# A two-request encoder layer: weight slabs of one 128-row chunk by 1024 columns, and a second selection over 112 sums

## The chip, the cores and the metric

The kernel runs on one core of one Trainium2 chip. The metric is the device time of one execution in microseconds (us). TensorE is called PE here (its weight loads PEld), VectorE DVE, ScalarE ACT, GpSimd POOL and SyncE SP.

## What is computed

Two requests of 256 tokens (width 2048) go through one encoder layer with shared float32 weights. Cut to what matters:

```python
def encoder_layer(x, ...):
    h = rms_norm(x, g_mix)
    proj = h @ w_in                                  # 2048 x 10240
    qa, ka, va, qb, kb, vb, ga, gb = split(proj)
    ...                                              # norms, rotations, two attentions: oa, ob
    merged = sigmoid(ga) * (oa @ w_br_a) + sigmoid(gb) * (ob @ w_br_b)
    x = x + merged @ w_out
    return x + peer(rms_norm(x, g_ffn), w_pq, sub_keys, u_emb, v_emb)

def peer(h, w_pq, sub_keys, u_emb, v_emb):
    q = (h @ w_pq).reshape(t, 8, 2, 128)
    s = einsum('thcd,hcnd->thcn', q, sub_keys)       # 8 heads, 2 key sets, 128 keys
    v1, i1 = top_k(s[:, :, 0], 16)
    v2, i2 = top_k(s[:, :, 1], 16)
    cand = v1[..., :, None] + v2[..., None, :]       # 16 x 16 sums of each head
    cv, ci = top_k(cand.reshape(t, 8, 256), 16)      # the second selection
    e = i1[ci // 16] * 128 + i2[ci % 16]
    g = softmax(cv)
    return sum over e of g * gelu(u_emb[e] . h) * v_emb[e]
```

## The kernel before

All instructions are written out by hand per engine; the engines meet by counting semaphores. Each request goes through the same phases in order, and at a phase's end every engine drains and waits for the others (`enter`, `leave`, L239 to L246): normalise, qkv projection, attention, gate projection, branch (oa and ob times their weights), out projection, normalise, pq projection, and the selection of the experts. Behind the second request come the two table phases, twice: products with `u_emb` and with `v_emb` for the second request's experts as dense blocks.

**Weight slabs.** In the projection phases the weights come in slabs of 512 KB: 128 partitions by two 128-row chunks by 512 columns (`w`, L137, a ring of 4). SP issues each load when the low part of the slab four places earlier has been made (`load`, L254 to L257). ACT rounds a slab to `w_hi` (`split_hi`, L331 to L334) as soon as PE has done the slab two places earlier; DVE makes the rest `w_lo` (`split_lo`, L705 to L708); both have two buffers. PE then runs three parts, `w_hi` with the high and the low half of the activations, and `w_lo` with the high half (`slab`, L1168 to L1190): 12 matmuls of 512 columns in the "rows" form (qkv, out) or 24 of 256 columns in the "columns" form (gate, branch, pq). A column tile of 512 columns is 8 slabs into two PSUM banks, and two such pairs of banks take turns (`stream`, L1192 to L1200). A finished tile is copied out while the next one runs: by ACT in qkv (L508), gate (L564) and pq (L607), by DVE in branch (`gated` L920 to L926, `summed` L928, `merged_lo` L932, with ACT's `merged_out` L570 between them) and out (`residual` L958). The last tile of a phase is copied out behind the last matmul.

**Beside it, in the second request** DVE works through gathered rows of `u_emb` for the first request's experts (`turn`, L710 to L723; POOL gathers a row with an indirect DMA, L316): `turns(r, m)` does so for r = 1 only, about one row for every two slabs.

**The selection.** For each block of 128 tokens DVE runs `top16` (L982 to L996) over the 16 rows of 128 scores, in five passes (maximum of eight, their places, replacing them, again maximum and places). Then it adds all 16 x 16 pairs of values (`cand`, L1000 to L1003), runs `top16` over the 8 rows of 256 sums (L1005), and turns the places back into pairs of keys (L1010 to L1028: quotient and remainder by 16, a comparison with 0 to 15, a product, a sum). In the first request nothing runs beside it. In the second, `beside` (L731) puts 64 slabs of the first `u_emb` table phase between its steps: DVE makes their low parts and takes three rows for every four of them, and PE transposes each slab and multiplies it (L1217, L1230).

## Time and profile before

| | us |
|---|---|
| Median of 3 runs | 3834.93 |
| Lowest and highest of them | 3808.77 and 3835.82 |
| The profiled execution | 3826.8 |
| Its span in the trace | 3825.0 |

The profiled execution lies between the lowest run and the median; 1.8 us of it lie outside the span. All durations below are from that one execution. Busy times of PE are unions of matmuls that overlap in the pipeline, so busy time divided by their number is what one adds, and the mean duration of one is longer.

### The profile page before, as it was taken

What the parts mean: (1) busy time and instruction counts of PE and PEld (TensorE: products, weight loads), DVE (VectorE), ACT (ScalarE), POOL (GpSimd) and SP (SyncE); (2) the same over time, 40 slices, a digit from 0 to 9 for tenths busy, and PEclk for the clock granted to TensorE, in tenths of its full rate; (3) what the DMA queues carried; (4) which work ended last, traced back from release to release, by engine and by line L of the source; (5) the groups of instructions that cost most, each with busy time, mean ns of one, the idle gap of its engine ahead of it and who ended that gap; (6) DMA issues with size and microseconds to landing.
All of it is one profiled execution on the core that took longest, in us unless ns stands there. A gap on an engine that the chain in (4) does not pass through costs nothing.

```text
span 3825.0 us, 56576 instructions
## 1 busy us (share of the span) xinstructions
PE 3377.2 (88%) x21532; PEld 3042.0 (80%) x21534; DVE 3005.6 (79%) x3611; ACT 1414.4 (37%) x1966; POOL 700.9 (18%) x516
## 2 busy tenths in 40 slices
PE   8997999890898648989888899999998899999997
PEld 6875998790677538987888899987777899997776
DVE  4664445549799887898789999988887899998887
ACT  4544443440444313433433233334443233334443
POOL 0000000000222442222211112212222222223221
PEclk9999999995899869999899999999999999999998
DMA  6660655551798888999878877869999999999998
GB/s 203 195 181 18 182 178 201 175 177 55 274 345 320 306 298 325 366 359 370 307 274 290 295 261 280 290 234 374 373 372 396 376 400 407 397 408 367 374 365 313
DMA packets 297048, 1116.76 MB, mean 292 GB/s; under 512 B 25424, under 2 KB 25808, under 8 KB 227792
## 3 DMA queue, kind: packets, MB, share of 16 engines
q1 hardware_dynamic: 208640, 528.55, 40.0%
q0 software_dynamic: 73728, 536.90, 36.3%
q10 hardware_dynamic: 14544, 49.58, 3.4%
q8 instruction: 75, 1.23, 0.1%
q14 instruction: 61, 0.50, 0.0%
HBM read 1096.06 MB, written 18.87 MB: 291 GB/s over the span
## 4 chain that ended last, share of the span: by engine, by line
PE 59%; DVE 24%; DMA 10%; ACT 4%; issue 3%; DVEq 1%; ACTq 0%; SPq 0%; PEldq 0%
PE ps L1186 16%; PE ps L1182 14%; PE ps L1230 12%; PE ps L1424 8%; DVE rows L717 7%; DMA w<-v_emb 6%; PE ps L1217 4%; DVE w_lo L707 3%; DVE w_lo L727 2%; ACT w_hi L334 2%; DVE acc L722 1%; PE ps L1268 1%; DMA coefs<-weights 1%; DMA w<-w_in 1%; PE ps L1306 1%
## 5 line engine op out<-in xcount | busy, mean ns | idle before, releaser
L707 DVE TENSOR_TENSOR w_lo<-w,w_hi 128x1024 fp32r<-128x1024 f32 x752 | 917.6, 1224 | 562.6 <-ACT w_hi L334 560.0
L334 ACT ACTIVATE w_hi<-w 128x1024 fp32r<-128x1024 f32 x752 | 796.7, 1061 | 1246.4 <-PE ps L1186 377.8
L316 POOL DMA_INDIRECT rows<-u_emb,eidx x256 | 374.4, 1463 | 2072.5 <-DVE dots L717 1146.9
L722 DVE SCALAR_TENSOR_TENSOR acc<-rows,coef,acc 128x2048 f32<-128x2048 f32 x256 | 600.1, 2344 | 1.2 <-DMA rows<-v_emb,eidx 1.2
L717 DVE CUSTOM_DVE_ANT_0 rows<-rows,h 128x2048 f32<-128x2048 f32 x256 | 582.5, 2282 | 1.9 <-ACTq L246 1.9
L316 POOL DMA_INDIRECT rows<-v_emb,eidx x256 | 326.3, 1275 | 1016.5 <-DVE acc L722 985.5
L387 ACT ACTIVATE w_hi<-ps 128x1024 fp32r<-128x1024 f32 x256 | 263.0, 1028 | 481.2 <-PE ps L1217 477.0
L727 DVE TENSOR_TENSOR w_lo<-ps,w_hi 128x1024 fp32r<-128x1024 f32 x256 | 311.7, 1217 | 45.5 <-ACT w_hi L387 44.9
L1230 PE MATMUL ps<-ht_hi,w_lo 128*128 128x256 f32 x2048 | 294.3, 287 | 44.4 <-DVE w_lo L727 44.2
L1230 PE MATMUL ps<-ht_hi,w_hi 128*128 128x256 f32 x2048 | 308.6, 293 | 2.4 <-ACT w_hi L387 2.4
L1230 PEld LDWEIGHTS ps<-ht_hi,w_lo 128*128 128x128 f32 x2048 | 265.4, 193 | 52.8 <-DVE w_lo L727 52.3
L1182 PE MATMUL ps<-w_hi,ht_hi 128*128 128x512 f32 x1024 | 280.7, 397 | 21.2 <-ACT w_hi L334 21.2
L1424 PE MATMUL ps<-w_hi,c_hi 128*128 128x512 f32 x1024 | 280.3, 396 | 20.0 <-ACT c_hi L660 11.8
L1182 PE MATMUL ps<-w_lo,ht_hi 128*128 128x512 f32 x1024 | 278.7, 394 | 21.1 <-DVE w_lo L707 21.0
L1424 PE MATMUL ps<-w_hi,c_lo 128*128 128x512 f32 x1024 | 283.7, 399 | 8.3 <-DVE c_lo L1141 3.3
L1230 PE MATMUL ps<-ht_lo,w_hi 128*128 128x256 f32 x2048 | 288.3, 284 | 0.0
L1217 PE MATMUL ps<-ident,w 128*128 128x128 f32 x2048 | 271.8, 277 | 9.0 <-ACTq L246 7.1
L1182 PE MATMUL ps<-w_hi,ht_lo 128*128 128x512 f32 x1024 | 278.6, 395 | 0.0
L1424 PE MATMUL ps<-w_lo,c_hi 128*128 128x512 f32 x1024 | 276.6, 392 | 0.0
L1230 PEld LDWEIGHTS ps<-ht_lo,w_hi 128*128 128x128 f32 x2048 | 264.8, 193 | 0.0
L1230 PEld LDWEIGHTS ps<-ht_hi,w_hi 128*128 128x128 f32 x2048 | 262.3, 191 | 2.9 <-ACT w_hi L387 2.8
L1424 PEld LDWEIGHTS ps<-w_hi,c_hi 128*128 128x128 f32 x1024 | 190.9, 189 | 71.7 <-ACT c_hi L660 16.8
(179 smaller groups left out, 4423.8 us busy)
## 6 DMA issues: line engine op xcount, KB each, us to landing
w<-w_in SPq DMA_DIRECT2D x320, 512.0 KB, 3.7
w<-u_emb SPq DMA_DIRECT2D x256, 512.0 KB, 7.3
w<-v_emb SPq DMA_DIRECT2D x256, 512.0 KB, 8.2
w<-w_out SPq DMA_DIRECT2D x64, 512.0 KB, 5.8
w<-w_pq SPq DMA_DIRECT2D x64, 512.0 KB, 5.9
w<-w_br_b SPq DMA_DIRECT2D x32, 512.0 KB, 5.1
w<-w_br_a SPq DMA_DIRECT2D x16, 512.0 KB, 4.4
weights<-stash ACTq DMA_DIRECT2D x32, 256.0 KB, 5.7
```

Of the source, the lines that this page charges most:

```text
L316: pool.indirect_dma_start(rows[:, n_ % ROWS, :], None, emb, bass.IndirectOffsetOnAxis(ap=eidx[:, t, c:c + 1], axis=0)).then_inc(row_in[n_ ...
L334: act.activation(w_hi[:, j % 2, :, :], w[:, j % RING, :, :], ACT.Copy).then_inc(hi_ready, 1)
L387: act.activation(w_hi[:, j % 2, :, :], ps[:, 2 * (j % 2):2 * (j % 2) + 2, :], ACT.Copy).then_inc(hi_ready, 1)
L707: dve.tensor_tensor(w_lo[:, j % 2, :, :], w[:, j % RING, :, :], w_hi[:, j % 2, :, :].bitcast(F32), ALU.subtract).then_inc(lo_ready, 1)
L717: dve.tensor_tensor_reduce(out=row, in0=row, in1=h2[0][:, t, :], scale=1.0, scalar=0.0, op0=ALU.mult, op1=ALU.add, accum_out=dots[:, t, c: ...
L722: dve.scalar_tensor_tensor(acc[:, t, :], row, coef[:, t, c:c + 1], acc[:, t, :], ALU.mult, ALU.add).then_inc(used, 1)
L727: dve.tensor_tensor(w_lo[:, j % 2, :, :], ps[:, 2 * (j % 2):2 * (j % 2) + 2, :], w_hi[:, j % 2, :, :].bitcast(F32), ALU.subtract).then_inc ...
L1182: ins = pe.matmul(ps[:, b0 + t, :], other[:, k, t * P:(t + 1) * P], wt[:, j % 2, kk, :], start=start, stop=stop)
L1186: ins = pe.matmul(ps[:, b0 + q // 2, (q % 2) * TOK:(q % 2 + 1) * TOK], wt[:, j % 2, kk, q * P:(q + 1) * P], other[:, k, :], start=start an ...
L1217: ins = pe.transpose(ps[:, 2 * (j % 2) + k // 4, k % 4 * P:(k % 4 + 1) * P], w[:, j % RING, k // 4, k % 4 * P:(k % 4 + 1) * P], ident[:, :])
L1230: ins = pe.matmul(ps[:, 4 + par, 0:TOK], wt[:, c, k // 4, k % 4 * P:(k % 4 + 1) * P], other[:, 8 * c + k, :], start=(c == 0 and part == 0 ...
L1424: ins = pe.matmul(ps[:, 4 * t + 2 * c + k, :], cf[:, b % 2, t * P:(t + 1) * P], wt[:, j % 2, k, :], start=False, stop=True, skip_group_che ...
```

## The change

Three things are changed. First, a slab is one 128-row chunk by 1024 columns (still 512 KB), so a group of 1024 columns is 16 slabs into four open PSUM banks, and the two halves of PSUM take turns. All loops over slabs, the counting of finished tiles (`acc_free`) and the places at which tiles are copied out follow from that: two copies of 1024 elements after the slabs 2 and 3 of the next group, and two behind a phase's last slab. The loops of ACT, and of DVE and SP in qkv, are written out. Second, the column tiles of qkv are taken in another order, so that 1024 neighbouring columns make a slab (one group takes two tiles that are apart). Third, the second selection runs over 112 sums of a head in place of 256: 4 x 16 and 12 x 4, with the place decoded accordingly.

```diff
-BR_A, BR_SLABS = 2, 6
+BR_A, BR_SLABS = 4, 12
+WIDE = SK * CT
+ACC0 = 4
+FULL, STUB = 4, 4
+N_FULL = FULL * TOPK
+N_CAND = N_FULL + (TOPK - FULL) * STUB
...
-TILE_ORDER = (0, 3, 1, 4, 2, 5, 9, 10, 11, 6, 7, 8)
+PAIR_COLUMN = (0, 2, 4, 9, 6, 7)
+PAIR_KEYS = ((0, 0), (0, 1), (1, 1))
+SPLIT_PAIR, SPLIT_STEP = 4, 5
...
-                sp.dma_start(w[:, slot, :, :], src).then_inc(w_loaded[slot], 16)
+                sp.dma_start(w[:, slot, :, :].rearrange("p h c -> p (h c)"), src).then_inc(w_loaded[slot], 16)
...
-                    for c in range(2):
-                        for j in range(SPC):
-                            g_ = i * (2 * SPC) + (ph["g0"] + SPC * c + j)
-                            n0 = i * (2 * CT) + (col0 + c * CT) if tiles is None else tiles(i, c)
-                            load(view[j, :, :, bass.ds(n0, CT)], j % RING, g_)
+                    for j in range(KC):
+                        load(view[j, :, bass.ds(n0, WIDE)], j % RING, i * KC + (ph["g0"] + j))
...
+                def out(i, half):
+                    act.wait_ge(slab_done, ph["g0"] + KC * (i + 1) + 2)
+                    evacuate(2 * i + half, 4 * (i % 2) + 2 * half).then_inc(acc_free, 1)
+
+                for i in range(ph["pairs"]):
+                    for j in range(KC):
+                        split_hi(ph["g0"] + KC * i + j, j)
+                        if i and j in (2, 3):
+                            out(i - 1, j - 2)
+                        if j < SPC:
+                            beside(i, j)
+                for half in range(2):
+                    out(ph["pairs"] - 1, half)
...
-                for ct in range(4):
+                for ct in range(2):
                     for k in range(BR_SLABS):
                         gg = ph["branch"]["g0"] + BR_SLABS * ct + k
                         split_lo(gg, gg % RING)
                         turns(r, 0 if k % 3 == 2 else 1)
-                        if k == 1 and ct:
-                            gated(ct - 1, 1)
-                        if k == 2 and ct:
-                            summed(ct - 1)
-                        if k == 4:
+                        if ct and k in (0, 1):
+                            gated(k, 1)
+                            summed(k)
+                        if ct and k in (3, 4):
+                            merged_lo(k - 3)
+                        if k in (6, 7):
                             if ct:
-                                merged_lo(ct - 1)
-                                dve.wait_ge(m1_free, 4 * r + ct)
-                            gated(ct, 0)
-                gated(3, 1)
-                summed(3)
+                                dve.wait_ge(m1_free, 4 * r + k - 5)
+                            gated(2 * ct + k - 6, 0)
+                for ct in (2, 3):
+                    gated(ct, 1)
+                    summed(ct)
+                merged_lo(2)
                 merged_lo(3)
...
-                    own.after(dve, dve.tensor_tensor(
-                        cand[:, :, :].rearrange("p h (a b) -> p h a b", a=TOPK),
-                        pairs_v[:, :, 0, :].unsqueeze(3).to_broadcast([P, PH, TOPK, TOPK]),
-                        pairs_v[:, :, 1, :].unsqueeze(2).to_broadcast([P, PH, TOPK, TOPK]), ALU.add))
+                    for a0, na, nb, c0 in ((0, FULL, TOPK, 0), (FULL, TOPK - FULL, STUB, N_FULL)):
+                        ins = dve.tensor_tensor(
+                            cand[:, :, c0:c0 + na * nb].rearrange("p h (a b) -> p h a b", a=na),
+                            pairs_v[:, :, 0, a0:a0 + na].unsqueeze(3).to_broadcast([P, PH, na, nb]),
+                            pairs_v[:, :, 1, 0:nb].unsqueeze(2).to_broadcast([P, PH, na, nb]), ALU.add)
+                    own.after(dve, ins)
...
-                    for kk in range(SK):
-                        k = ks + kk
-                        start = first and part == 0 and kk == 0
-                        stop = last and part == 2 and kk == SK - 1
-                        if form == "rows":
-                            for t in range(NT):
-                                ins = pe.matmul(ps[:, b0 + t, :], other[:, k, t * P:(t + 1) * P], wt[:, j % 2, kk, :],
+                    start, stop = first and part == 0, last and part == 2
+                    if form == "rows":
+                        for t in range(NT):
+                            for half in range(2):
+                                ins = pe.matmul(ps[:, b0 + 2 * half + t, :], other[:, k, t * P:(t + 1) * P], wt[:, j % 2, half, :],
                                                 start=start, stop=stop)
```

The out phase's `residual(2)` and the pq phase's third copy (`pq_out(2)`) move behind the last slab in the same way. In pq the 16 transposes of the keys go into the banks of the first half of PSUM, and wait for its copies.

On DVE, the first block of the first request's selection reads like this before, from the sums to the first decoded place (`cand` are the sums, `cv` and `ci` the chosen values and places, `gsel` the weights, `cpart` and `cpf` the decoded place):

```order
L1001 TENSOR_TENSOR cand<-topv 128x2048
L992 MAX cv<-cand 128x8 x8
L993 MAX_INDEX ci<-cv,cand 128x8 x8
L994 MATCH_REPLACE cand<-cv,cand 128x256 x8
L995 MAX cv<-cand 128x8 x8
L996 MAX_INDEX ci<-cv,cand 128x8 x8
L1007 TENSOR_TENSOR gsel_60<-cv 128x128
L1015 TENSOR_SCALAR cpart<-ci 128x128
L1018 CAST cpf<-cpart 128x128
```

and the same place now:

```order
L1010 TENSOR_TENSOR cand<-topv 128x8x64
L1010 TENSOR_TENSOR cand<-topv 128x8x48
L1000 MAX cv<-cand 128x8 x8
L1001 MAX_INDEX ci<-cv,cand 128x8 x8
L1002 MATCH_REPLACE cand<-cv,cand 128x112 x8
L1003 MAX cv<-cand 128x8 x8
L1004 MAX_INDEX ci<-cv,cand 128x8 x8
L1017 TENSOR_TENSOR gsel_60<-cv 128x128
L1025 TENSOR_SCALAR cpart_104<-ci 128x128
L1026 TENSOR_SCALAR cpart_104<-ci 128x128
L1027 CAST cpf_105<-cpart_104 128x256
L1028 SCALAR_TENSOR_TENSOR cpf<-cpf_105 128x128
```

The 40 steps over sums are as many as before, on 112 elements in place of 256. The sums take two instructions, and the first key's place four in place of two; the second key's place, further on, takes six in place of two (two TENSOR_SCALAR, two CAST, a SCALAR_TENSOR_TENSOR and a TENSOR_TENSOR).

On DVE, the end of the first request's branch phase reads like this before (`m_75` and `m_76` are the gated products of the two sides, `w_lo` the slabs' low parts, `x_71` the residual of the next phase):

```order
L923 TENSOR_TENSOR m_75<-ps,sg 128x1024
L707 TENSOR_TENSOR w_lo<-w,w_hi 128x1024
L923 TENSOR_TENSOR m_76<-ps,sg 128x1024
L930 TENSOR_TENSOR m_75<-m_75,m_76 128x1024
L934 TENSOR_TENSOR ht_lo<-m_75,ht_hi 128x1024
L707 TENSOR_TENSOR w_lo<-w,w_hi 128x1024 x12
```

and now:

```order
L927 TENSOR_TENSOR m_75<-ps,sg 128x1024
L715 TENSOR_TENSOR w_lo<-w,w_hi 128x1024 x4
L927 TENSOR_TENSOR m_76<-ps,sg 128x1024
L935 TENSOR_TENSOR m_75<-m_75,m_76 128x1024
L927 TENSOR_TENSOR m_76<-ps,sg 128x1024
L935 TENSOR_TENSOR m_75<-m_75,m_76 128x1024
L939 TENSOR_TENSOR ht_lo<-m_75,ht_hi 128x1024 x2
L715 TENSOR_TENSOR w_lo<-w,w_hi 128x1024 x19
```

Behind the last slab's low part stand six instructions in place of three, and the slabs of the next phase come behind them.

On ACT, the end of the first request's gate phase, with the branch phase's first slabs behind it, reads like this before (`sg` are the gates):

```order
L334 ACTIVATE w_hi<-w 128x1024
L361 REGISTER_ALU
L361 COMPARE_AND_BRANCH
L564 ACTIVATE sg<-ps 128x1024
L334 ACTIVATE w_hi<-w 128x1024 x10
```

and now:

```order
L568 ACTIVATE sg<-ps 128x1024
L346 ACTIVATE w_hi<-w 128x1024
L568 ACTIVATE sg<-ps 128x1024
L346 ACTIVATE w_hi<-w 128x1024 x12
L568 ACTIVATE sg<-ps 128x1024 x2
L346 ACTIVATE w_hi<-w 128x1024 x15
```

Two copies stand between the last slab of the phase and the first of the next in place of one, and two with one slab between them early in each group, in place of one in every eight slabs.

## Rows read from the trace of the kernel before

**Rows 1.** The page's head: span of the profiled execution

```profile
span 3825.0 us, 56576 instructions
```

**Rows 2.** By stage: us, length, busy PE, PEld, DVE, ACT, POOL (count), clock, DMA, GB/s

```profile
25.00:296.00 271.00, 266.56 (x1152) 219.38 (x1152) 159.55 (x266) 132.77 (x249) 0.00 (x0) 0.98 0.63 186
380.00:568.00 188.00, 185.82 (x1536) 185.62 (x1536) 78.34 (x64) 76.11 (x74) 0.00 (x0) 0.99 0.61 179
568.00:645.00 77.00, 69.46 (x577) 69.29 (x577) 47.78 (x41) 29.69 (x30) 0.00 (x0) 0.98 0.52 168
856.00:971.00 115.00, 0.17 (x2) 0.00 (x0) 106.98 (x415) 7.99 (x10) 3.89 (x4) 0.52 0.17 64
1640.00:1728.00 88.00, 73.48 (x577) 71.44 (x578) 81.82 (x73) 29.73 (x29) 23.16 (x16) 0.94 0.92 346
1945.00:2226.00 281.00, 247.89 (x1998) 241.55 (x1999) 273.16 (x561) 81.06 (x99) 43.11 (x46) 0.98 0.81 284
```

**Rows 3.** Groups of PE's matmuls by line (x count, busy us, mean ns, idle before)

```profile
L1182 PE MATMUL ps<-w_hi,ht_hi 128*128 128x512 f32 x1024 | 280.7, 397 | 21.2 <-ACT w_hi L334 21.2
L1424 PE MATMUL ps<-w_hi,c_hi 128*128 128x512 f32 x1024 | 280.3, 396 | 20.0 <-ACT c_hi L660 11.8 <-ACT c_hi L663 4.8 <-ACT w_hi L334 3.3
```

**Rows 4.** Groups of DVE's selection steps by line and shape

```profile
L993 DVE FIND_INDEX8 topi<-topv,s 128x8 uint32<-128x128 f32 x64 | 16.8, 284 | 0.0
L994 DVE MATCH_REPLACE8 s<-topv,s 128x128 f32<-128x128 f32 x64 | 16.8, 276 | 0.0
L992 DVE MAX8 topv<-s 128x8 f32<-128x128 f32 x64 | 13.0, 277 | 20.0 <-ACT s L619 19.9
L993 DVE FIND_INDEX8 ci<-cv,cand 128x8 uint32<-128x256 f32 x32 | 12.7, 416 | 0.0
L994 DVE MATCH_REPLACE8 cand<-cv,cand 128x256 f32<-128x256 f32 x32 | 12.7, 408 | 0.0
L992 DVE MAX8 cv<-cand 128x8 f32<-128x256 f32 x32 | 11.0, 409 | 0.1
L1001 DVE TENSOR_TENSOR cand<-topv 128x2048 f32<-128x2048 f32 x4 | 9.3, 2322 | 0.1
L1018 DVE CAST cpf<-cpart 128x128 f32<-128x128 uint32 x8 | 1.8, 227 | 0.3
L999 DVE CAST topf<-topi 128x256 f32<-128x256 uint32 x4 | 1.2, 289 | 0.1
```

**Rows 5.** PE's group that waits, in the second request's selection, 1945 to 2226 us

```profile
L1230 PE MATMUL ps<-ht_hi,w_lo 128*128 128x256 f32 x496 | 74.3, 294 | 30.1 <-DVE w_lo L727 29.9
```

**Rows 6.** Timeline at the ends of the first request's gate and branch phases (start, us)

```profile
565.93 1.02 ACT L564 ACTIVATE sg<-ps 128x1024 f32<-128x1024 f32 x1 [4.70 <-PE ps L1186]
...
568.40 1.19 PE L1186 MATMUL ps<-ot_hi,w_hi 128*128 128x256 f32 x8 [2.51 <-ACT w_hi L334]
...
637.78 1.23 DVE L923 TENSOR_TENSOR m<-ps,sg 128x1024 f32<-128x1024 f32 x1 [2.73 <-PE ps L1186]
...
644.89 1.22 PE L1182 MATMUL ps<-w_hi,ht_hi 128*128 128x512 f32 x2 [7.14 <-ACT w_hi L334]
```

**Rows 7.** PE's granted clock behind those two ends (columns as in the stage table)

```profile
568.40:572.40 4.00, 4.00 (x33) 4.00 (x34) 2.35 (x2) 1.60 (x2) 0.00 (x0) 1.00 0.32 104
644.90:648.90 4.00, 4.00 (x10) 3.13 (x11) 2.36 (x2) 0.88 (x1) 0.00 (x0) 0.50 0.96 406
```

**Rows 8.** SP's DMA queue in two stretches, 385 to 560 and 2940 to 3400 us

```profile
q1 hardware_dynamic: 16470, 31.74, 62.4%
...
q1 hardware_dynamic: 16988, 61.86, 33.9%
```

**Rows 9.** Waits in the second request, 980 to 1937 us (us, times, longest)

```profile
ACT w_hi L334 <- DMA w<-w_in: 27.8, 17, 3.4
...
PE ps L1182 <- ACT w_hi L334: 11.2, 6, 7.1
...
PE ps L1186 <- ACT w_hi L334: 10.7, 7, 2.8
```

More of the change, by code:

```diff
@@ L571, in merged_out @@
                     act.wait_ge(merged, 4 * r + ct + 1)
[L572 to L573 removed]
+                    act.activation(ht_hi[:, 4 * ct:4 * ct + 4, :], m1[:, 4 * (ct % 2):4 * (ct % 2) + 4, :], ACT.Copy).then_inc(merged_hi, 1)
+                for ct in range(2):
                     for k in range(BR_SLABS):
@@ L1164, in _, with slab @@
             pe.sem_inc(slab_done, 2)
-            pe.sem_inc(acc_free, 2)
+            pe.sem_inc(acc_free, ACC0)
             pe.sem_inc(a_free, 2)
-            def slab(g_, j, ks, form, lhs, b0, first, last):
+            def slab(g_, j, k, form, lhs, b0, first, last):
                 hi, lo = lhs
@@ L1192, in stream, with pair @@
             def stream(ph, form):
-                def pair(i):
-                    for c in range(2):
-                        pe.wait_ge(acc_free, i * 2 + (ph["a0"] + c + 1))
-                        for j in range(SPC):
-                            slab(i * (2 * SPC) + (ph["g0"] + SPC * c + j), j, SK * j, form, (ht_hi, ht_lo), 2 * c,
-                                 j == 0, j == SPC - 1)
-                with pe.Fori(0, ph["pairs"]) as i:
-                    pair(i)
+                def pair(i, par):
+                    pe.wait_ge(acc_free, i * 4 + (ph["a0"] + 2 * par + 2))
+                    for j in range(KC):
+                        slab(i * (2 * KC) + (ph["g0"] + KC * par + j), j, j, form, (ht_hi, ht_lo), 4 * par, j == 0, j == KC - 1)
+                if ph["pairs"] > 2:
+                    with pe.Fori(0, ph["pairs"] // 2) as i:
+                        for par in range(2):
+                            pair(i, par)
+                else:
+                    for par in range(2):
+                        pair(0, par)
             def normalise(k, src):
@@ L1354, in _ @@
                 gg = ph["branch"]["g0"]
-                for ct in range(4):
+                for ct in range(2):
                     for side, (k0, ns) in enumerate(((0, BR_A), (4, BR_SLABS - BR_A))):
-                        if ct >= 2:
-                            pe.wait_ge(acc_free, 2 + ph["branch"]["a0"] + 2 * (ct - 2) + side + 1)
+                        if ct:
+                            pe.wait_ge(acc_free, ACC0 + ph["branch"]["a0"] + 2 * side + 2)
                         for j in range(ns):
-                            slab(gg, gg, k0 + SK * j, "columns", (ot_hi, ot_lo), 4 * (ct % 2) + 2 * side, j == 0, j == ns - 1)
+                            slab(gg, gg, k0 + j, "columns", (ot_hi, ot_lo), 4 * side, j == 0, j == ns - 1)
                             gg += 1
```

174 lines of the change are left out of this document (84 added, 90 removed).

## The prediction

> **What bounds the kernel now.** I read the page's head first: the span is 3825.0 us [rows 1], and the execution's own time 3826.8 us, so 1.8 us lie outside it. Then I read the busy time by stage [rows 2], because the change touches every projection phase and the selection, and these have different limits. In the first request's qkv phase PE is busy 266.6 of 271 us, in its gate phase 185.8 of 188, while DVE is busy 78 and ACT 76 of those 188: PE bounds the projections, and the stream of weights hides behind it. In the branch phase PE is busy 69.5 of 77 us; the rest is mostly its end, where the last tile is still copied, summed and split. In the first request's selection (856 to 971 us) PE does nothing for 115 us and DVE is busy 107: a serial chain on DVE, with no cover. In the second request's selection DVE is busy 273.2 of 281 us and PE 247.9: DVE bounds it, with PE close behind. In the second request's branch phase, too, DVE leads (81.8 of 88 us, PE 73.5), because it takes gathered rows there.
>
> So an edit pays in PE's own time of a slab, in DVE's time in the two selections, or at the ends of phases. What it saves of transfers or of ACT in mid-phase is covered.
>
> **PE's own time of a slab.** The number and shape of matmuls stay: 12 of 512 columns or 24 of 256. Only their order changes. In the rows form two matmuls in a row now have the same stationary operand (the loop over `half` inside that over `t`). The trace of before shows such pairs already: the v_emb loop (L1422 to L1424) uses each stationary operand for two matmuls in a row, has as many of them, and takes 280.3 us for 1024, against 280.7 us for 1024 at L1182, where every one has its own [rows 3]. I cost it at 0.
>
> The Trainium skill ("TensorE: Matmul & The Clock Gate", in Part 3, "What overlaps and what doesn't") says that a weight load overlaps a running matmul only if they use different row groups, so that a load that can be dropped would be time won. Here it does not speak for a gain: PEld is busy 219 us inside PE's 267 us of the qkv phase [rows 2], and the two lines above cost the same.
>
> **The second selection.** DVE's three kinds of steps take 277, 284 and 276 ns on 128 elements and 409, 416 and 408 ns on 256 [rows 4]: 132 ns for 128 elements more, 1.03 ns for one. From 256 to 112 elements that is 148.5 ns for each step; a block has 40 steps (5 passes, 8 heads): -5.94 us. The sums now have 512 and 384 elements in place of 2048. The 2048 took 2322 ns; with 1.03 ns for an element the parts take 0.74 and 0.61: -0.97 us. The decoding grows by two instructions for the first key and four for the second. A cast of 128 takes 227 ns and one of 256 takes 289 [rows 4]; with 227 for an integer step and 289 for the others the additions are 0.58 and 1.10 us, and some 0.04 us for each of six further waits between dependent steps, 0.2 together (the idle time of the eight casts, 0.3 us, says so): +1.9 us. A block saves 5.0 us, a request (two blocks) 10.0 us.
>
> In the first request all of it is on the path: -10.0 us. In the second, DVE is the bound, and PE waits 29.9 us for low parts there [rows 5], so most of it is gained too; but the sums' passes shrink to where PE's own pace of a slab (247.9 us for 64 slabs, 3.9 us each) is late next. Bounds 0 and -10; I take -8, near the upper one, because PE has 33 us of idle time to give.
>
> **The ends of phases.** Two tiles now wait for the last slab instead of one. At gate's end ACT's copy takes 1.02 us and the next phase's first matmul comes 2.51 us after the last [rows 6]; one more copy makes it 1.02 us later. The same goes for qkv and pq: 3 x 1.02 us in a request. The out phase ends with one more sum on DVE, 1.23 us like the gated product [rows 6]. The branch phase's end runs `gated`, `summed`, ACT's copy, `merged_lo` before, in a gap of 7.14 us [rows 6]; now it is twice the first two (4.9 us), then ACT's copy beside the first low part, then the second: 7.4 in place of 4.7 us, +2.7. In the first request that makes 3.1 + 1.2 + 2.7 = +7.0 us. In the second request's branch phase DVE is the bound, its work is the same, only later in the phase, so that end costs nothing there: 3.1 + 1.2 = +4.3 us. Within the first request's second half of the branch phase a gated product and a sum now stand ahead of a low part twice: three steps of 1.23 us, 3.7 us, where PE takes 69.5 / 24 = 2.9 us for a slab and the low part is wanted two thirds of a slab later: +0.3 us, bounds 0 and 2.5.
>
> A longer gap can also cost clock. Behind gate's gap of 2.51 us the granted clock stayed at 1.00, that is 2.4 GHz; behind the 7.14 us at the end of branch it was 0.50, that is 1.2 GHz, for 4 us, and 10 matmuls ran in them [rows 7]. At the qkv phase's mean of 271 / 1152 = 0.235 us these 10 take 2.35 us, so a restart at the lower level costs 1.65 us. The gate gap becomes 3.5 us in both requests: between 0 and 3.3 us; I take 1.5.
>
> **Transfers and copies in mid-phase.** A slab's rows are now runs of 4 KB in place of 2. In the gate phase the queue took 62.4% of 16 engines over 175 us for 31.74 MB; in the second u_emb phase, whose slabs have 4 KB runs already, 33.9% over 460 us for 61.86 MB [rows 8]. That is 55 and 40 engine-us for a MB. The first request gains nothing from it, since PE waits for no slab there. In the second, ACT waits 27.8 us for w_in, but PE only 11.2 and 10.7 us for ACT in all the five phases, of which 7.1 and 2.8 are single waits [rows 9], the first as long as the branch gap above. So at most 4.1 + 10.7 = 15 us could go. How late a slab lands is set mostly by sharing the engines with the gathers (DMA share 0.92 [rows 2]), which stay: I take -1.5 us, bounds 0 and -15.
>
> The Trainium skill ("Perfetto Trace Analysis", "DMA Optimizations") says that going from 2 KB to 4 or 8 KB can improve throughput a great deal; the two queue rows agree in direction. By the rule the whole 15 us would go, which is a rival below; by the stage rows there is little for it to speed up.
>
> **The sum.** -10.0 - 8 + 7.0 + 4.3 + 0.3 + 1.5 - 1.5 = -6.4 us; against the profiled execution's 3826.8 that gives 3820 us. The median of the runs shown is 8.1 us above that execution and the lowest run 18 below it, so the runs scatter by more than the sum: what I forecast is no measurable change. About 1%, 38 us, is what a measurement of this kernel can tell from none.
>
> **The rivals.**
> 1. *The second request's selection gains nothing*, because PE's transposes and products take over wherever DVE gets faster. For it: PE is busy 247.9 of 281 us. Against it: PE waits 29.9 us for DVE there. The 8 us are missing: 3828 us.
> 2. *Slower: the two copies early in each group crowd ACT.* After the slabs 2 and 3 ACT has a split and a copy for each, 2 x 1.03 us (76.11 us for 74 instructions [rows 2]), of a slab's 188 / 64 = 2.9 us. If a slab lands more than 0.9 us late just there, PE waits, twice for a group. There are 9 such groups in a request (5 in qkv, 3 in gate, 1 in pq), 36 copies in all; at 0.6 us for each that is +22: 3842 us. For it: ACT waits 27.8 us for w_in in the second request. Against it: as many copies stood in mid-phase before, one in 8 slabs, and PE lost little.
> 3. *The longer runs end the late landings*: -15 in place of -1.5 us: 3806 us. For it: 27% less engine time for a MB. Against it: the gathers share the engines and stay.
> 4. *The second matmul with the same stationary operand gets faster.* Half of the 3072 matmuls in rows form would fall from 0.235 us to 512 columns at 2.4 GHz, 0.213 us: -34 us: 3786 us. Against it stands the v_emb loop [rows 3].
>
> **How the numbers follow.** I give the forecast 0.56, rival 1 0.17, rival 2 0.10, rival 3 0.13 and rival 4 0.04. The range reaches from 3793 us (rival 3 with the lower runs' scatter) to 3842 us (rival 2). The forecast's own range, from the bounds of its terms, is 3805 to 3833. Rival 4 and the low end of rival 3 with a low run make the chance of faster by over 1%: 0.1; rival 2 with a high run makes slower: 0.07; the rest, 0.83, is within 1%.
>
> **What would show it.** In the changed kernel's profile: the first selection's stretch without PE shrinks from 115 to about 105 us; steps over 112 elements take about 0.26 us; the 1024 matmuls of a part in rows form still take about 280 us; the gaps at the ends of gate and branch in the first request are about 3.5 and 9.7 us; the second request's selection is shorter by about 8 us with PE's wait for low parts reduced. The prediction is wrong if the rows form's busy time falls, if PE's waits for ACT in the second request vanish or grow by more than 10 us, or if the second selection's stretch does not shrink.

## The result, and the profile after

| | kernel before | changed kernel |
|---|---|---|
| Median, us | 3824.24 (17 runs, 3808.77 to 3835.82) | 3801.66 (17 runs, 3792.22 to 3810.91) |
| Ratio of the times | | 0.9941 [0.9929, 0.9954] |
| The profiled execution, us | 3826.8 | 3799.5 |
| Its span, us | 3825.0 | 3797.7 |

The changed kernel is 0.59% faster, 22.6 us (17.6 to 27.2). That is inside the 1% which I called no change and inside the range, but more than three times the 6.4 us of the sum, and 3801.7 us lies below the forecast's own range, 3805 to 3833.

The page of the changed kernel, head and first row of the engines:

```profile
span 3797.7 us, 55865 instructions
...
PE 3362.9 (89%) x21532; PEld 3036.1 (80%) x21534; DVE 2981.3 (79%) x3639; ACT 1414.7 (37%) x1966; POOL 711.7 (19%) x516
```

The stages that [rows 2] show of before, now in the changed kernel. From the top: qkv, gate and branch of the first request, branch of the second, and the selections of the first and the second. Columns: stretch, its length, busy time (count) of PE, PEld, DVE, ACT, POOL, granted clock, DMA share, GB/s.

```profile
25.00:297.00 272.00, 266.42 (x1152) 219.12 (x1152) 159.56 (x266) 132.83 (x248) 0.00 (x0) 0.98 0.62 185
380.40:568.30 187.90, 184.54 (x1536) 184.33 (x1536) 78.31 (x64) 76.54 (x74) 0.00 (x0) 1.00 0.60 179
568.36:649.60 81.24, 71.70 (x576) 71.49 (x576) 47.81 (x40) 29.30 (x29) 0.00 (x0) 0.92 0.50 159
...
1640.30:1728.30 88.00, 72.39 (x576) 71.00 (x576) 81.86 (x72) 29.31 (x29) 20.93 (x16) 0.96 0.89 339
...
857.84:968.91 111.07, 7.41 (x65) 7.25 (x65) 98.25 (x442) 12.17 (x17) 3.88 (x4) 0.54 0.18 66
1936.44:2226.48 290.04, 259.05 (x2119) 253.45 (x2119) 270.73 (x591) 89.14 (x112) 45.00 (x48) 0.98 0.81 290
```

The two selections of the kernel before, cut in the same way, from PE's first product with the keys to its first matmul of the next phase:

```profile
848.75:971.06 122.31, 7.41 (x64) 7.25 (x65) 109.69 (x428) 12.17 (x17) 3.89 (x4) 0.55 0.16 60
1937.58:2239.52 301.94, 263.58 (x2118) 256.06 (x2119) 282.19 (x576) 89.13 (x112) 44.99 (x48) 0.97 0.80 280
```

The reader is to see three things. The selections are shorter by 11.24 us (122.31 to 111.07) and 11.90 us (301.94 to 290.04), and DVE's busy time in them fell by about as much (109.69 to 98.25, 282.19 to 270.73). PE's busy time in the qkv phase is what it was (266.4 us; 266.6 before). The first request's branch phase, whose work is the same, is longer by nearly 5 us (from one phase's first matmul to the next's 76.49 before and 81.31 now), at a granted clock of 0.92 in place of 0.98.

DVE's groups in the selection of the changed kernel (mean ns behind the busy time), the lines that answer to [rows 4]:

```profile
L1001 DVE FIND_INDEX8 ci<-cv,cand 128x8 uint32<-128x112 f32 x32 | 8.0, 268 | 0.0
...
L1002 DVE MATCH_REPLACE8 cand<-cv,cand 128x112 f32<-128x112 f32 x32 | 7.9, 258 | 0.0
L1000 DVE MAX8 cv<-cand 128x8 f32<-128x112 f32 x32 | 6.2, 261 | 0.1
...
L1010 DVE TENSOR_TENSOR cand<-topv 128x512 f32<-128x512 f32 x4 | 2.9, 722 | 0.1
...
L1010 DVE TENSOR_TENSOR cand<-topv 128x384 f32<-128x384 f32 x4 | 2.2, 547 | 0.0
...
L1027 DVE CAST cpf<-cpart 128x256 f32<-128x256 uint32 x4 | 1.2, 294 | 0.1
...
L1025 DVE TENSOR_SCALAR cpart<-ci 128x128 uint32<-128x128 uint32 x4 | 0.9, 218 | 0.0
```

A step over 112 sums takes 258 to 268 ns where one over 256 took 408 to 416. PE's matmuls of a part in the rows form, and the v_emb loop beside it, as in [rows 3]:

```profile
L1198 PE MATMUL ps<-w_hi,ht_hi 128*128 128x512 f32 x1024 | 280.3, 396 | 26.6 <-ACT w_hi L346 26.6
...
L1445 PE MATMUL ps<-w_hi,c_hi 128*128 128x512 f32 x1024 | 278.2, 394 | 16.8 <-ACT c_hi L668 13.7 <-ACT c_hi L671 2.6 <-ACT w_hi L346 0.2
```

280.3 us for 1024 matmuls, 280.7 before: nothing was won in PE. And the timeline of the changed kernel at the ends that [rows 6] show of before (start, duration, engine, idle time before it in brackets):

```profile
564.97 1.94 ACT L568 ACTIVATE sg<-ps 128x1024 f32<-128x1024 f32 x2 [4.63 <-PE ps L1203]
...
568.36 2.05 PE L1203 MATMUL ps<-ot_hi,w_hi 128*128 128x256 f32 x8 [3.42 <-ACT w_hi L346]
...
640.10 1.22 DVE L927 TENSOR_TENSOR m<-ps,sg 128x1024 f32<-128x1024 f32 x1 [3.38 <-PE ps L1203]
641.35 1.22 DVE L935 TENSOR_TENSOR m<-m,m 128x1024 f32<-128x1024 f32 x1
642.50 1.22 DVE L927 TENSOR_TENSOR m<-ps,sg 128x1024 f32<-128x1024 f32 x1
...
643.74 1.23 DVE L935 TENSOR_TENSOR m<-m,m 128x1024 f32<-128x1024 f32 x1
644.89 2.43 DVE L939 TENSOR_TENSOR ht_lo<-m,ht_hi 128x1024 fp32r<-128x1024 f32 x2
...
649.66 1.20 PE L1198 MATMUL ps<-w_hi,ht_hi 128*128 128x512 f32 x2 [9.61 <-ACT w_hi L346]
```

Two sigmoids (1.94 us) stand where one stood, and PE's gap behind the gate phase is 3.42 us in place of 2.51. Behind the branch phase four sums and products run one after the other before the low parts, and the gap is 9.61 us in place of 7.14. The out phase ends 1.1 us later in the same way (PE's gap before the transposes is 11.47 us; 10.35 before).

Where the time went, from one profile of each: the selections give 23.1 us; the eight stages gate, branch, out and pq of both requests cost 9.1 more (936.7 to 945.8, the sum of their lengths, each from its first matmul to the first one behind it); and the four table phases, which the diff does not touch, are 14.3 us shorter (1568.2 to 1553.9). This last item was in no step of the prediction. (The expectations below say 21 us for the selections and 16 for the table phases: they end the second selection at its last slab but one, so that its last 2.2 us of gain stand with the table phases.) The experiments ask for each of the three.

### The profile page after: what moved, and what is told of

Read it like the earlier page. It is cut to its first block, busy times and chain, and to the rows that moved or that the text cites. A ratio compares the mean times of both kernels' runs of the same rounds, so it can differ in the third digit from the quotient of the medians.

```text
span 3797.7 us, 55865 instructions
## 1 busy us (share of the span) xinstructions
PE 3362.9 (89%) x21532; PEld 3036.1 (80%) x21534; DVE 2981.3 (79%) x3639; ACT 1414.7 (37%) x1966; POOL 711.7 (19%) x516
## 3 DMA queue, kind: packets, MB, share of 16 engines
q0 software_dynamic: 73728, 536.90, 36.7%
## 4 chain that ended last, share of the span: by engine, by line
PE 64%; DVE 22%; DMA 7%; ACT 4%; issue 2%; DVEq 1%; ACTq 0%; SPq 0%; PEldq 0%
PE ps L1203 17%; PE ps L1198 14%; PE ps L1250 13%; PE ps L1445 11%; DVE rows L725 6%; DMA w<-v_emb 4%; PE ps L1237 4%; DVE w_lo L715 3%; DVE w_lo L735 2%; ACT w_hi L346 1%; PE ps L1288 1%; DVE acc L730 1%; DMA coefs<-weights 1%; DMA w<-w_in 1%; DVE pick L1079 1%
## 5 line engine op out<-in xcount | busy, mean ns | idle before, releaser
L328 POOL DMA_INDIRECT rows<-u_emb,eidx x256 | 377.2, 1473 | 2056.7 <-DVE dots L725 1127.7
L328 POOL DMA_INDIRECT rows<-v_emb,eidx x256 | 334.3, 1306 | 994.2 <-DVE acc L730 961.2
L1198 PE MATMUL ps<-w_hi,ht_hi 128*128 128x512 f32 x1024 | 280.3, 396 | 26.6 <-ACT w_hi L346 26.6
L1198 PEld LDWEIGHTS ps<-w_hi,ht_hi 128*128 128x128 f32 x1024 | 195.3, 192 | 70.1 <-issue 19.6
```

Of the source, the lines that this page charges most:

```text
L328: pool.indirect_dma_start(rows[:, n_ % ROWS, :], None, emb, bass.IndirectOffsetOnAxis(ap=eidx[:, t, c:c + 1], axis=0)).then_inc(row_in[n_ ...
L1198: ins = pe.matmul(ps[:, b0 + 2 * half + t, :], other[:, k, t * P:(t + 1) * P], wt[:, j % 2, half, :], start=start, stop=stop)
```

## The experiments

### The selection alone, three times

The kernel before with the 112 sums and their decoding, on the narrow slabs:

```diff
+FULL, STUB = 4, 4
+N_FULL = FULL * TOPK
+N_CAND = N_FULL + (TOPK - FULL) * STUB
...
-    cand = at("cand", R_RAW + 40960, [PH, TOPK * TOPK], F32)
+    cand = at("cand", R_RAW + 40960, [PH, N_CAND], F32)
```

The 112 sums are enough because both lists are sorted: the sum of the a-th and the b-th value has a·b - 1 others that are not smaller, so apart from ties it can be among the 16 largest only if a·b is at most 16, and from a = 5 on that leaves the first three columns.

> The kernel before with the second selection over 112 sums alone; the slabs stay two chunks by 512. Theory A (the selections give all of the gain, about -21 us in the two stages, the slabs cost about 10 us at the ends of phases, and the shorter table phases of the changed kernel's profile, -16 us, are scatter): -21 us, ratio 0.9945, faster than the changed kernel's -22.6 us by nothing or little because the table phases of both are alike. Theory B (the wide slabs make the table phases shorter, -12 to -16 us, in every execution): -21 us here as well, but then the slabs alone are faster than before. Theory C (an earlier end of the selection shifts gathers and slabs so that the table phases get shorter): -33 to -37 us, ratio 0.991.

> The kernel before with the shorter selection alone, once more. If the runs of 2 KB decide over the v_emb phases, they take 378 us or more and 368.5 us or more again. If they only scatter, there is an even chance for each to fall below the longest of the 4 KB kernels (377.2 and 366.8 us). Ratio to the kernel before about 0.994 either way.

> The kernel before with the shorter selection alone, for a third time, as the partner of the run above. 21 us of selection by the stages: ratio 0.9945 if they carry over whole; 0.993 to 0.994 as in the two earlier runs of it. The v_emb phases in the profile again at 378 us or more and 368 us or more.

Measured: ratios to before of 0.9941 [0.992, 0.9962], 0.9926 [0.9909, 0.9943] and 0.992 [0.9904, 0.9936]. In the profiles the first request's selection lasts 111.07, 111.08 and 111.11 us and the second's 290.46, 290.41 and 290.37: the same as in the changed kernel. So the selection alone gives all that the changed kernel gives, or more, and the second request's part is gained too: rival 1 is wrong. Theory A's ratio lies inside the first interval but above the two others; theory C's 0.991 lies only inside those two, and table phases shorter by 12 to 16 us are not in the profiles (the v_emb phases of the first take 381.6 and 368.7 us, and 380.0 and 371.1 before). The one line of PE that waited 29.9 us for low parts [rows 5] now reads, in the changed kernel's second selection (over the whole stage the two waits are 31.1 and 23.9 us):

```profile
L1250 PE MATMUL ps<-ht_hi,w_lo 128*128 128x256 f32 x496 | 72.5, 289 | 23.9 <-DVE w_lo L735 23.9
```

DVE is still what is waited for, and PE has not taken over.

### The slabs alone

The changed kernel with the second selection over 256 sums, as before:

```diff
-                    for a0, na, nb, c0 in ((0, FULL, TOPK, 0), (FULL, TOPK - FULL, STUB, N_FULL)):
...
+                    own.after(dve, dve.tensor_tensor(
+                        cand[:, :, :].rearrange("p h (a b) -> p h a b", a=TOPK),
```

> The changed kernel with the second selection over 256 sums as before; the slabs are one chunk by 1024. Theory A: +10 us, ratio 1.0026, the first request's phases ahead of its selection 9 us longer, the second's about 1 us. Theory B: -2 to -6 us, ratio 0.999, with the v_emb phases at about 374 and 365 us in place of 380 and 371. Theory C: +10 us, with the v_emb phases at 380 and 371.

Measured: 3830.04 us, ratio 1.002 [1.0002, 1.0038]: 7.6 us slower than before (0.8 to 14.5). The time is what theories A and C said, the v_emb phases of the profile (374.2 and 365.8 us) are what B said; more on them below. The wide slabs by themselves are a small loss, of the size that the ends of the phases explain: the eight stages from gate to pq last 936.7 to 944.8 us in five profiles with narrow slabs (mean 940.0) and 945.8 to 948.1 in five with wide ones in runs of 4 KB and whole last slabs (mean 946.9).

### No shared stationary operand

In the rows form the loop over the two halves goes outside, so that no two matmuls in a row have the same stationary operand:

```diff
-                        for t in range(NT):
-                            for half in range(2):
+                        for half in range(2):
+                            for t in range(NT):
```

> The changed kernel with the two loops of the rows form exchanged: each stationary operand is loaded for one matmul of 512 columns, then another, so that no two matmuls in a row share it. If a shared operand saves nothing (as predicted): no change against the changed kernel, about 280 us busy for 1024 matmuls of a part, ratio to before 0.994. If it saves something: up to 34 us more, ratio up to 1.003.

Measured: 3801.24 us, ratio 0.9949 [0.9931, 0.9968], no difference to the changed kernel. PE's group in that kernel:

```profile
L1198 PE MATMUL ps<-w_hi,ht_hi 128*128 128x512 f32 x1024 | 278.4, 394 | 26.0 <-ACT w_hi L346 26.0
```

278.4 us for 1024 without sharing, 280.3 with it: rival 4 is wrong. In either order the weight loads run beside the matmuls: from 25 to 297 us PEld is busy 219.23 us inside PE's 265.90 here, 219.12 inside 266.42 in the changed kernel.

### Finishing the last slab half by half, twice

If the ends cost the 7 us, they must come back when the first of the two copies is covered. In the last slab of each group PE does all three parts for the left 512 columns and then for the right ones; a new semaphore lets the left half's copy start there:

```diff
+                halves = ((0,), (1,)) if last else ((0, 1),)
+                for hs in halves:
...
+                    if hs == (0,):
+                        ins.then_inc(half_done, 1)
...
-                for half in range(2):
-                    out(ph["pairs"] - 1, half)
+                act.wait_ge(half_done, a_groups(ph))
+                evacuate(2 * ph["pairs"] - 2, 4 * ((ph["pairs"] - 1) % 2)).then_inc(acc_free, 1)
+                out(ph["pairs"] - 1, 1)
```

> The changed kernel, but in the last slab of each group PE runs all three parts of the left 512 columns first and then those of the right 512, and the left half's copy (ACT in qkv, gate and pq, DVE in branch and out) waits only for the left half. If the stages up to the second selection lengthened because two tiles are copied behind the last slab (branch +4.8, out +1.9, pq +2.4 in the first request), most of that returns: a slab's second half lasts about 1.4 us and covers the first copy, so gate's end gap comes 1.0 us nearer, branch falls from 81.3 to about 79, out from 101.6 to about 100, and the two requests together gain 6 to 10 us: about 3793 us where the changed kernel has 3801.7. If those stages are long for another reason (the restart at the lower clock, or when slabs land), the ends move by under 0.3 us each and the time stays at about 3801.

> The changed kernel whose last slab of each group is finished half by half, once more, beside the shorter selection alone. By the stages of the profiles the ends of the phases cost the wide slabs 8 us over the narrow ones (947 against 939 us for the eight stages from gate to pq), and finishing half by half gave 10.7 us back (936). If the times follow, this kernel is 2 to 3 us below the selection alone and its ratio to before is about 0.992. If something else in the wide slabs costs time that the profiled executions do not show, it stays 2 us or more above the selection alone, at 0.994 to 0.995.

The timeline of the first of the two, at the ends of gate and branch of the first request:

```profile
563.45 1.02 ACT L573 ACTIVATE sg<-ps 128x1024 f32<-128x1024 f32 x1 [3.20 <-PE ps L1218]
...
564.88 1.02 ACT L573 ACTIVATE sg<-ps 128x1024 f32<-128x1024 f32 x1 [0.41 <-PE ps L1218]
...
567.35 2.04 PE L1218 MATMUL ps<-ot_hi,w_hi 128*128 128x256 f32 x8 [2.50 <-ACT w_hi L350]
...
646.30 1.19 PE L1213 MATMUL ps<-w_hi,ht_hi 128*128 128x512 f32 x2 [8.17 <-ACT w_hi L350]
```

The first sigmoid now runs while PE finishes the right half, gate's gap is 2.50 us as it was before the change, and the branch gap is 8.17 us in place of 9.61. The eight stages from gate to pq take 936.2 and 935.1 us, 11 us less than with whole last slabs: the ends do cost what the timeline says, and the clock behind them (below) with them. The times do not show it. In its first run this kernel had a median of 3797.65 us, ratio 0.9943 [0.9926, 0.996], where the changed kernel beside it had 3797.47. In the second it had 3793.05, ratio 0.9922 [0.9907, 0.9936], and the selection alone beside it 3795.35. It is the lowest median of all kernels here, and 2.3 us below its partner as was expected, but these intervals overlap almost wholly: no version was shown to be faster than the selection alone.

### Runs of 2 KB under wide slabs

Two kernels separate the length of the runs from the width of the slabs. In the first, the slabs of gate, branch, out and pq take two column tiles that lie apart, so that a row is two runs of 2 KB; for that SP's loops are written out. The second has SP's written-out loops with runs of 4 KB:

```diff
-                    pair(0, col0)
-                    with sp.Fori(1, ph["pairs"]) as i:
-                        pair(i, i * WIDE + col0)
+                    for i in range(n_):
+                        for j in range(KC):
+                            halves = view[j, :, col0:col0 + n_ * WIDE].rearrange("p (h c) -> p h c", h=2)[:, :, i * CT:(i + 1) * CT]
+                            load_split(halves, j % RING, i * KC + ph["g0"] + j)
...
+                    for i in range(ph["pairs"]):
+                        for j in range(KC):
+                            load(view[j, :, i * WIDE + col0:(i + 1) * WIDE + col0], j % RING, i * KC + ph["g0"] + j)
```

> The changed kernel, but in gate, branch, out and pq a slab takes two column tiles that are apart, so that its rows are again runs of 2 KB; the tiles are put where they belong. If the longer runs matter for the second request's late slabs (rival 3): its branch, out and pq phases get 3 to 8 us longer, w_out and w_pq land 5.8 to 5.9 us after their issue as before in place of 4.7 to 4.9. If not: no change beyond 2 us.

> The wide slabs of two tiles apart, in runs of 2 KB, once more. By the length of the runs: v_emb phases of 378 us or more and 368.5 us or more, as before, and a time some 5 us above that of the changed kernel. By scatter: one of the two phases, or both, below 377.2 and 366.8 us, and no difference in time to the changed kernel.

> The changed kernel with SP's loops over slabs written out, as in the kernel of two tiles apart, but with runs of 4 KB: it differs from the changed kernel in SP's code alone, and from that one in the length of the runs. The two v_emb phases took 380 to 381.6 and 368.7 to 371.2 us in three profiles with narrow slabs, 382.5 and 368.6 in the one with wide slabs and runs of 2 KB, and 368.6 to 377.2 and 362.5 to 366.8 in five with runs of 4 KB. If the length of the runs decides, these are below 378 and below 367.5 here. If SP's written-out code does, they are at 380 to 382 and 368.5 or more. If they only scatter, either may come. Time about 3800 us.

Measured: ratios of 0.9955 [0.994, 0.997] and 0.9957 [0.9941, 0.9973] with runs of 2 KB, and 0.9943 [0.9928, 0.9959] for the written-out loops with 4 KB. In the time the longer runs are worth some 2 to 6 us (0.0006 to 0.0016 of 3824, against the four runs with 4 KB, the shorter selection and whole last slabs, at 0.9941, 0.9948, 0.9949 and 0.9943), within the intervals; not the 15 of rival 3. In the profiles, the second request's branch, out and pq stages together take 288.7 and 289.6 us with runs of 2 KB and 287.5 in the changed kernel: 1.2 and 2.1 us more, not the 3 to 8 that the first of the expectations named for rival 3. The eight stages from gate to pq of both requests (947.3 and 946.4 us) are as long as with runs of 4 KB (mean 946.9). The table phases are taken up below.

### Both kernels once more

> The kernel before, once more, for a second profile. If the 16 us by which the four table phases differed between the two profiles is scatter of stages that are bound by their loads, this profile's v_emb phases differ from the first one's (380.0 and 371.1 us) by several us, with no edit at all. If wide slabs or the shorter selection shorten them, they repeat within 1 us.

> The changed kernel, once more. The stages without loads from the tables (the first request's) repeat within 0.5 us if the granted clock does; the v_emb phases (373.8 and 364.6 us) differ by several us if they scatter, and by under 1 us if the wide slabs set them. Ratio to the kernel before about 0.994.

Measured: 3832.17 us (one execution) for the kernel before; 3797.47 us, ratio 0.9948 [0.993, 0.9966], for the changed one. Their v_emb phases in the profile: 378.1 and 371.2 us before, 368.6 and 366.0 after. So one kernel repeats within 0.1 to 5.1 us, and the difference between the two kernels was there again. Of the changed kernel's first request, qkv and the selection repeat within 0.1 us; gate, branch, out and pq differ by 0.9 to 1.4 us, each with another granted clock in its first four us (1.00 and 0.61 in gate, for one).

### The v_emb phases in all profiles

The stage table of the two v_emb phases, in the first profile of the kernel before:

```profile
2552.51:2932.50 379.99, 364.45 (x1536) 287.04 (x1536) 322.27 (x258) 153.81 (x190) 101.16 (x65) 0.99 0.96 368
3436.60:3807.70 371.10, 361.30 (x1538) 286.70 (x1536) 321.90 (x258) 153.74 (x190) 99.22 (x62) 0.99 0.95 361
```

and in that of the changed kernel:

```profile
2539.48:2913.23 373.75, 361.74 (x1536) 287.70 (x1536) 321.43 (x258) 153.85 (x190) 105.77 (x65) 0.99 0.98 374
3415.75:3780.38 364.63, 357.70 (x1538) 286.17 (x1536) 321.80 (x258) 153.89 (x190) 100.51 (x62) 1.00 0.96 368
```

The counts are the same, and so are the bytes: 374 GB/s over 373.75 us and 368 over 379.99 are both 139.8 MB, so the higher rate is the shorter stage told once more. The DMA share is 0.95 to 0.98, and PE is busy 96 to 98% of these stages; which of the two sets the length is not shown. Over all fourteen profiles (the kernels of two tiles have their runs of 2 KB in gate, branch, out and pq; the table slabs have 4 KB in every kernel):

| Projection slabs | first v_emb phase, us | second |
|---|---|---|
| runs of 2 KB: before (twice), selection alone (three times), wide of two tiles (twice) | 380.0, 378.1, 381.6, 379.6, 384.7, 382.5, 377.7 | 371.1, 371.2, 368.7, 369.5, 366.6, 368.6, 368.1 |
| runs of 4 KB: changed (twice), slabs alone, no shared operand, written out, half by half (twice) | 373.8, 368.6, 374.2, 377.2, 373.1, 374.9, 371.5 | 364.6, 366.0, 365.8, 362.5, 361.3, 366.8, 365.2 |

In the first phase no kernel of the one row reaches into the other; in the second they touch at 366.6 and 366.8. The means differ by 7.3 and 4.5 us. It goes with the length of the runs in the phases before, whose transfers are over by then, and not with the width of the slabs, SP's code or the selection. Of the limits that the expectations of the repeats named, the selection alone missed one (366.6 us against 368 or more) and the runs of 2 KB two, by 0.3 and 0.4 us. What carries it over into the table phases stays open.

It is also doubtful that it is there outside the profiled executions. The profiled execution was faster than the mean of the kernel's other executions in all seven 4 KB kernels, by 2.6 to 18.3 us, 5.5 in the mean. In the selection alone and the wide slabs of two tiles it was slower in four of five, by 3.6 to 15.1 us, and 2.6 faster in one; the two profiled executions of the kernel before were slower, too (3826.8 against a mean of 3824.4, 3832.17 against 3820.5). That is a shift of the size of the difference in the table phases, so I don't count these 14 us in the effect of the change. That they are a matter of the profiled execution alone is argued from this, not shown.

## Why the prediction was right, and where its terms were off

**The outcome and the way to it.** No change beyond 1% was right. That the time lies inside the range is in part luck: the low end, 3793, stood for rival 3, the longer runs, and this rival is wrong. As a difference, -22.6 us lies at the low edge of what the bounds of the terms add up to (-23.7 to +7.1, 3803 to 3834 us, where I wrote 3805 to 3833), and 15 of these 23.7 were for transfers; the time came from the selections.

**What bounds.** It held: PE's busy time in the projections did not move, and DVE's time in the selections came out nearly one to one.

**PE's own time of a slab, 0.** Right: 280.3 us against 280.7 for 1024 matmuls, and 278.4 without any shared operand.

**The second selection, -10.0 and -8.** The mechanism was right, the size too low: -11.24 and -11.90 us. Over all profiles the first request's selection takes 122.31 to 122.33 us with 256 sums (three profiles) and 111.07 to 111.11 with 112 (eleven), the second's 301.6 to 302.1 and 290.0 to 292.9. The groups show most of it. The five passes fell from 60.1 to 36.2 us over four blocks (their five lines added), 5.98 us for a block where I had 5.94; the sums from 9.3 to 5.1 us, 1.05 for a block (I had 0.97); the decoding costs 1.7 us for a block, ten groups of 0.9 or 1.2 us against 3.6 us before (I had 1.9). That makes 10.6 us for a request; the other 0.6 us of the first request and 1.3 of the second I did not follow. The term that was mis-sized is the -8: that "PE's own pace of a slab (...) is late next" took off 2 us where nothing is lost, since PE still waits 23.9 us for low parts, and -11.90 lies outside its bounds, 0 and -10.

**The ends of phases, +7.0 and +4.3.** The gaps came as worked out: gate +0.91 (forecast 1.02), out +1.12 (1.23), branch +2.47 (2.7). The +0.3 within the branch phase was nothing. One of the profiles with the wide slabs, of two tiles in 2 KB runs, kept the higher clock behind the gate gap of 3.42 us; its rows there, four us each, and the whole phase up to the out phase's first matmul:

```profile
573.27:577.27 4.00, 4.00 (x33) 4.00 (x34) 2.35 (x2) 1.60 (x2) 0.00 (x0) 1.00 0.29 97
577.27:581.27 4.00, 4.00 (x36) 4.00 (x35) 2.05 (x2) 1.33 (x2) 0.00 (x0) 1.00 0.74 232
573.27:652.22 78.95, 69.34 (x577) 69.17 (x577) 47.84 (x41) 29.39 (x29) 0.00 (x0) 0.97 0.51 163
```

78.95 us is 2.46 more than before the change (76.49), the longer gap and nothing else. That the second request's branch end costs nothing held too: the stage takes 88.06 us in place of 87.67.

**The clock, +1.5.** This is the term of the ends that was too small. In the changed kernel's profile the same two stretches behind the gate gap, and then two behind the gap ahead of the first request's pq phase:

```profile
568.36:572.36 4.00, 4.00 (x19) 4.00 (x20) 2.34 (x2) 0.80 (x1) 0.00 (x0) 0.50 0.43 142
572.36:576.36 4.00, 4.00 (x30) 4.00 (x30) 1.22 (x1) 1.06 (x1) 0.00 (x0) 0.83 0.34 120
...
759.94:763.94 4.00, 4.00 (x24) 4.00 (x25) 2.24 (x2) 0.80 (x1) 0.00 (x0) 0.69 1.03 414
763.94:767.94 4.00, 4.00 (x32) 4.00 (x31) 1.23 (x1) 1.49 (x3) 0.00 (x0) 0.88 0.95 315
```

Behind the gate gap PE ran at 1.2 GHz (granted clock 0.50) and did 19 matmuls in four us where it did 33 before [rows 7]. The whole stage took 81.31 us; against the 78.95 above that restart cost 2.4 us, where I had 1.65 for one. In the second request the clock stayed at 1.00 behind the same gap in all seven profiles, and fell behind the shorter gap of 2.5 us in three of the seven others, here in the third profile of the selection alone:

```profile
1625.75:1629.75 4.00, 4.00 (x19) 4.00 (x20) 4.00 (x4) 0.81 (x1) 0.30 (x1) 0.50 0.81 294
```

Ahead of the first request's pq phase I had forecast nothing, as the gap there grew only from 2.92 to 3.01 us; the stage is 2.4 us longer, of which 1.0 is the second copy at its end, so about 1.4 us is this restart. With another 0.7 us in the out phase (+1.93 less the 1.2 of its sum) the clock cost some 4.5 us in the first request. The gate phase gave about 1.3 of them back in this one profile: it took 187.98 us with the longer end against 188.33, at a granted clock of 1.00 in its first four us against 0.64. The six other profiles of wide slabs with whole last slabs do not have that (189.4 to 189.5 us).

**Transfers, -1.5.** Too small by some 2 us, and in one place. ACT's waits and PE's waits for ACT in the second request, in the changed kernel from 977 to 1937 us, as in [rows 9]:

```profile
ACT w_hi L346 <- DMA w<-w_in: 25.1, 18, 2.8
...
PE ps L1198 <- ACT w_hi L346: 14.1, 4, 9.6
...
PE ps L1203 <- ACT w_hi L346: 9.2, 4, 3.4
```

Nearly all of PE's waits are single gaps at phase ends (the longest are those of 9.6 and 3.4 us), so the copies did not crowd ACT in mid-phase: rival 2 is wrong. Only one place gained: the second request's pq phase went from 100.62 to 97.89 us although it has one copy of 1.0 us more at its end, so nearly 4 us were won there. Before, one slab was late in it, and PE's clock fell behind the gap:

```profile
1860.73 1.95 PE L1186 MATMUL ps<-ht_hi,w_hi 128*128 128x256 f32 x8 [1.84 <-ACT w_hi L334]
...
1860.70:1864.30 3.60, 3.57 (x17) 3.58 (x18) 3.60 (x4) 1.06 (x1) 0.00 (x0) 0.53 0.98 378
```

The gap is 1.84 us, and the rest of the 4 is about what a restart of the clock costs (1.4 to 2.4 us above). The changed kernel has no gap inside this phase. The loads of `w_pq` from 1840 to 1935 us (KB each, median us to landing) seem to say why. Before:

```profile
w<-w_pq SPq DMA_DIRECT2D x26, 512.0 KB, 7.1
```

and now:

```profile
w<-w_pq SPq DMA_DIRECT2D x28, 512.0 KB, 5.9
```

But the length of the runs explains little of it. The kernel of wide slabs in runs of 2 KB lands these loads as late as before, or later (medians of 7.3 and 8.8 us in its two profiles), and has most of the gain: 98.79 and 99.06 us, with one gap of 0.65 and 0.63 us inside the phase. PE's waits for ACT in this phase in the first of the two, the 3.0 being the one at its start:

```profile
PE ps L1210 <- ACT w_hi L353: 3.7, 2, 3.0
```

And with SP's loops written out and runs of 4 KB the median is 7.4 us, at 97.89 us for the phase. With narrow slabs the gaps inside the phase add up to 1.8 and 2.1 us before and to 4.6 to 5.6 us with the selection alone. So the late slab goes with the width, and the longer runs gave about 1 us of nearly 4; by what way the width ends it stays open.

The Trainium skill ("Perfetto Trace Analysis", "DMA Optimizations") lets one expect a great deal of going from 2 to 4 KB. In the changed kernel the loads did land sooner, but a stream that is hidden behind PE has only the places where it is late to give: here this one phase, and little of that by the runs.

**The sum, -6.4.** Without the selection its terms make +11.6 us; measured for the slabs alone were +7.6 (0.8 to 14.5), and the stages from gate to pq of all profiles show +7: larger costs of the clock and a larger gain in the second request's pq phase nearly cancel. The selection was 5.1 us low (23.1 where I had 18). Together these would give about -15.5 us (-23.1 + 7.6); -22.6 (17.6 to 27.2) was measured, which the interval of the slabs alone still allows. The selection alone was 22.6, 28.3 and 30.6 us faster than before in its three runs (14.5 to 30.6, 21.8 to 34.8 and 24.5 to 36.7, their ratios times 3824), with 22.7 us of it in its two stages. Only the last of these intervals leaves the 22.7 out. Whether the time falls by more than the stages show, and why, stays open.

## What to carry to other kernels

When a change has two parts, the part that sits on a serial chain of the engine that bounds a stage is worth its instruction counts times their durations, here to within a tenth or so (10.6 us by the counts, 11.2 and 11.9 in the stages); the part that rearranges covered work is worth its ends. Wider open accumulators mean more to copy out behind the last matmul, once for each phase, and finishing the last slab half by half takes that back in the stages, though the times here do not show it. Don't read a difference of some 10 us out of one profile in phases that the diff doesn't touch: compare with the other executions' times first.

## What the runs showed that I had not expected

- The clock behind a gap is not decided by the gap alone. Behind the same 3.42 us at the first request's gate end, seven profiles have a granted clock over the first four us of 0.50 (four times), 0.69 (twice) and 1.00 (once); behind 2.50 or 2.51 us there, 1.00 in six and 0.59 in one. In the second request it is the other way round: behind the 3.42 us it is 1.00 in all seven, and behind 2.50 or 2.51 us it is 1.00 in four and 0.64, 0.64 and 0.50 in three. Ahead of the first request's pq phase a gap of 2.92 us left it at 1.00 in all five kernels with narrow slabs, and one of 3.01 or 3.02 us was followed by 0.50 to 0.69 in all nine with wide ones. The gap ahead of the transposes just before (10.35 us, and 11.47 with wide slabs) does not explain it, since it is 10.35 again in the two profiles of the kernel that finishes half by half. What decides it stays open. The Trainium skill ("TensorE: Matmul & The Clock Gate", "Part 1: The HAM clock gate") says that the number of slow matmuls at a start varies from run to run of one kernel; these rows agree, with a cost of 2.4, 1.5 or 0 us behind one and the same gap (branch stages of 81.3, 80.4 and 78.95 us; the first two are two profiles of the changed kernel).
- The v_emb phases, with the same transfers and the same code, took 7.3 and 4.5 us less in profiles of kernels whose earlier weight slabs came in runs of 4 KB.
